# Scaling the window's exponentials on GpSimd instead of VectorE

### Which function is being tuned?

```python
p_c = masked_softmax(jnp.einsum('bghtd,bgnd->bghtn', qblk, k_cmp) * scale, cmask)
o_c = jnp.einsum('bghtn,bgnd->bghtd', p_c.astype(dt), v_cmp)
...
p_s = masked_softmax(s_s.reshape(...), smask)
o_s = jnp.einsum('bghtkp,bgtkpd->bghtd', p_s, vg)
...
p_w = masked_softmax(jnp.einsum('bghtd,bgsd->bghts', qblk, kwin) * scale, wmask)
o_w = jnp.einsum('bghts,bgsd->bghtd', p_w.astype(dt), vwin)
...
return jnp.einsum('bshcd,bshc->bshd', out, g).reshape(B, S, ATTN_DIM)
```

### What was edited?

For each pair, the two multiplications over 640 window keys go from VectorE's queue to GpSimd's, with a semaphore of their own, on which TensorE waits for chunks 4 to 6. GpSimd does those of pairs 0 to 2 ahead of splitting the norms and those of pair 3 behind it. Before VectorE writes new factors for the window, it waits until GpSimd has used the old ones. The two other sets stay on VectorE.

```diff
-    scaled_for = [1, 1, 2, 2, 3, 4, 6]
+    scaled_for = [1, 1, 2, 2, 2, 2, 4]
+    win_scaled_for = {4: 1, 5: 2, 6: 2}
...
+        win_scaled = sem("winscaled")
...
+            def scale_window(j):
+                pool.wait_ge(factor, 3 * j + 3)
+                for g in range(2):
+                    x = PB[:, j % 2, g, at[WIN]:at[WIN] + width[WIN]]
+                    pool.tensor_scalar(x, x, SC[:, WIN, g:g + 1], None, ALU.mult).then_inc(win_scaled, 1)
+
+            scale_window(0)
+            scale_window(1)
+            scale_window(2)
             pool.wait_ge(norms, 1)
             pool.tensor_copy(R_PARTS, R).then_inc(rounded, 1)
...
+            pool.wait_ge(rounded, steps)
+            scale_window(3)
...
-                pe.wait_ge(scaled, 6 * j + scaled_for[k])
+                pe.wait_ge(scaled, 4 * j + scaled_for[k])
+                if k in win_scaled_for:
+                    pe.wait_ge(win_scaled, 2 * j + win_scaled_for[k])
...
                 gate = VT[:, QT, 256:TOKC].rearrange("p (g j c) -> p c j g", g=2, c=3)
+                if j > 0 and WIN in kinds:
+                    dve.wait_ge(win_scaled, 2 * j)
...
                 factors(j, [CMP, WIN])
-                scale(j, WIN)
                 scale(j, CMP)
```

### What does the profiler show before the change?

How to read it: one execution, slowest core, us unless ns; L and a number is a source line. 1 busy time by engine, 2 the same in 40 slices (tenths; PEclk the granted TensorE clock), 3 DMA queues, 4 the chain that set the end, 5 groups by cost and what they waited for, 6 DMA issues and landing times. The chain is left out here.

```text
span 662.7 us, 16151 instructions; the slowest of 8 cores (652.6 to 662.7 us)
## 1 busy us (share of the span) xinstructions
PE 570.7 (86%) x6994; PEld 450.3 (68%) x6994; DVE 401.3 (61%) x649; ACT 287.7 (43%) x441; POOL 131.8 (20%) x106
## 2 busy tenths in 40 slices
PE   3999999999898768977787888787887678999996
PEld 2878788888796355662466777676654456778885
DVE  3861337927418746867664556555424497899994
ACT  5721201011215535654534444444213565878782
POOL 0031211314300010215365454353000000000000
PEclk9999999999999787999879988998899898999999
DMA  8522121112462523000310102011042598699970
GB/s 236 187 63 64 32 53 44 52 44 63 119 206 62 160 88 123 2 1 1 106 57 3 37 4 94 8 66 36 4 160 72 175 303 295 213 317 341 327 260 33
DMA packets 21701, 74.77 MB, mean 113 GB/s; under 512 B 2560, under 2 KB 3456, under 8 KB 21248
## 3 DMA queue, kind: packets, MB, share of 16 engines
q1 hardware_dynamic: 21488, 73.71, 34.8%
q10 hardware_dynamic: 144, 0.04, 0.0%
HBM read 73.21 MB, written 0.52 MB: 111 GB/s over the span
## 5 line engine op out<-in xcount | busy, mean ns | idle before, releaser
L339 PE MATMUL psum<-u,split 128*128 128x512 f32 (+1 forms) x248 | 93.5, 377 | 13.5 <-DVE u L394 10.7
L576 DVE TENSOR_TENSOR last_split<-kept,last_split 128x1024 fp32r<-128x1024 f32 x80 | 93.3, 1219 | 4.0 <-ACT last_split L571 4.0
L340 PE MATMUL psum<-u,split 128*128 128x512 f32 (+1 forms) x248 | 92.3, 372 | 0.0
L341 PE MATMUL psum<-u,split 128*128 128x512 f32 (+1 forms) x248 | 92.2, 372 | 0.0
L571 ACT ACTIVATE last_split<-kept 128x1024 fp32r<-128x1024 f32 x80 | 78.4, 1051 | 0.0
L285 ACT ACTIVATE split<-raw 128x1024 fp32r<-128x1024 f32 x16 | 17.0, 1061 | 117.3 <-PE psum L341 110.9
L269 POOL TENSOR_TENSOR split<-raw,split 128x1024 fp32r<-128x1024 f32 x16 | 40.3, 2523 | 132.5 <-ACT split L285 132.5
L339 PEld LDWEIGHTS psum<-u,split 128*128 128x128 f32 x248 | 47.4, 191 | 23.5 <-DVE u L394 10.7
L583 PE MATMUL psum<-last_split,own_split 128*128 128x512 f32 x144 | 58.7, 408 | 5.1 <-DVE own_split L2208 2.2
L585 PE MATMUL psum<-last_split,own_split 128*128 128x512 f32 x144 | 57.2, 397 | 0.0
L584 PE MATMUL psum<-last_split,own_split 128*128 128x512 f32 x144 | 57.1, 396 | 0.0
(11 more groups left out here) (307 smaller groups left out, 1162.5 us busy)
## 6 DMA issues: line engine op xcount, KB each, us to landing
kept<-w_last SPq DMA_DIRECT2D x80, 512.0 KB, 7.2
raw<-w_first SPq DMA_DIRECT2D x16, 512.0 KB, 4.0
kept<-w_own SPq DMA_DIRECT2D x11, 512.0 KB, 5.7
tiles_rk<-x SPq DMA_DIRECT2D x8, 512.0 KB, 12.1
raw<-w_own SPq DMA_DIRECT2D x4, 512.0 KB, 8.6
kept<-w SPq DMA_DIRECT2D x2, 1024.0 KB, 8.5
attn_tiles<-w_tok SPq DMA_DIRECT2D x1, 1120.0 KB, 9.3
tiles_rk<-w_own SPq DMA_DIRECT2D x2, 512.0 KB, 6.1
```

Source lines behind the costliest of these rows:

```text
L339: pe.matmul(out, W[:, s, 0, c, :], hi_of(U)[:, c, cols], start=c == 0, stop=False)
L340: pe.matmul(out, W[:, s, 0, c, :], lo_of(U)[:, c, cols], start=False, stop=False)
L341: last = pe.matmul(out, W[:, s, 1, c, :], hi_of(U)[:, c, cols], start=False, stop=c == KC - 1)
L576: dve.tensor_tensor(W[:, 1], self.raw[self.raw_slot(u)[0]], W[:, 0].bitcast(F32), ALU.subtract).then_inc(self.split, 1)
```

### How long did it take before?

| | before |
|---|---|
| time, median of 3 runs | 674.19 us (667.85 to 692.24) |
| profiled execution, its own time | 664.9 us |
| profiled execution, span of the slowest core | 662.7 us |
| TensorE (PE) busy | 570.7 us, 86% |
| VectorE (DVE) busy | 401.3 us, 61% |
| ScalarE (ACT) busy | 287.7 us, 43% |
| GpSimd (POOL) busy | 131.8 us, 20% |

### Faster or slower?

Slower: a run takes 1.0% more time than it did.

The changed kernel is slower by 1.0%: the ratio to the kernel before is 1.010, with an interval of 1.0077 to 1.0123, or 6.7 us on 668.55 us. Runs in which the cores of a die show a lower granted clock and a longer time are left out of the ratio but not of the medians. The 674.19 us known before the prediction was the median of three runs, one of which took 692.24 us; with more runs the median of the kernel before is 668.55 us.

The account below looks back on a forecast made before the run. TensorE was taken to bound most of the stretch and VectorE part of it; 2.2 us gained less 1 us for the last pair gave about 1.2 us off 674.19 us, forecast as 672.8 us, range 666 to 680 us.

Parts of the forecast that it names:

- What VectorE gives up: Attention's head pairs: 1.1 us from the second pair's removed scalings, up to 1.1 us from later norm splitting; 2.2 us gained.
- The price of GpSimd's operation: One window scaling of 128x640 on GpSimd: estimated at 0.7 to 1.6 us, likeliest 0.8 us.
- Covered in the first three pairs: Pairs 0 to 2: two GpSimd scalings last some 1.6 us, TensorE needs the first chunk over 2 us after VectorE's operations began.
- 1 us for the last pair behind the seven splitting operations: Last pair: its scaling queues on GpSimd behind seven norm-splitting operations; 1 us taken back from the gain.
- The other side as told: Window scalings take 1.6 us and wait for VectorE; chunks 1 to 2 us late, last pair's 4; some 681 us, no own chance.

### Why was the prediction wrong?

The kernel took 1.0% more (ratio 1.010, interval 1.0077 to 1.0123), where 0.2% less was forecast. The main cause: one scaling of 128x640 takes GpSimd 1.94 us (median; 1.87 us at the least) and the two of a pair 3.8 to 4.3 us, and TensorE, which gets to them 1.4 to 2.2 us after the factors are ready, waits for their end. With no window scaling at all the attention stage took 52.9 us, with one of the two on GpSimd 54.5 us, with both 61.5 us, and before the change 54.9 us.

That the 676.14 us lie within the stated range of 666 to 680 us is luck: the forecast of 672.8 us started from 674.19 us, which is 5.6 us above the median of more runs, and it named the wrong direction. Its sum of 1.2 us would give 673.0 us; the 672.8 us come from rounding to 0.2%.

- **What VectorE gives up: right in sum.** The forecast was that taking two operations of 0.551 us per pair from VectorE, and moving the split of the norms out of the third pair, is worth 2.2 us. With the window scaling left out, and the split as late as in the changed kernel, the stage was 2.0 us shorter than before. How much of it is the work given up and how much the later split was not measured.
- **The price of GpSimd's operation: wrong, and the step that failed.** The forecast took 0.7 to 1.6 us, likeliest 0.8 us, from a copy of 128x1024 in 1.04 us and a two-input operation of 128x512 in 1.28 us. It took for granted that an operation with one tensor input lies between the copy and the two-input operation. It lies above both: 1.94 us, or 3.0 ns for each column, against 1.0 ns for the copy and 2.5 ns for the two-input operation. When the two-input form with the factor repeated replaced it, the same product took 1.25 us.
- **"Covered in the first three pairs": wrong, as a consequence.** The forecast read the room, over 2 us, from the second pair. In the kernel before TensorE came to the first window chunk 1.9, 2.2, 1.4 and 1.4 us after the factors were ready. Two scalings of 0.8 us each, the first of which is enough for that chunk, would by these figures have fitted; a pair of 3.8 us or more doesn't. Per pair, from the first transpose of one pair to that of the next, the kernel before took 10.8, 11.2 and 11.0 us, the changed kernel 12.8, 11.8 and 11.2 us, the one without window scaling 10.7, 10.5 and 9.6 us.
- **1 us for the last pair behind the seven splitting operations: wrong in cause and in size.** GpSimd had finished them and stood idle for 0.47 us until VectorE had the factors. The last pair lost most for another reason: no scores of a next pair come between, and nothing hides the scaling. From its first transpose to the end of its last product it took 12.0 us, against 8.7 us before. With only this pair's window put back on VectorE, the stage took 58.2 us in place of 61.5 us, half of the whole loss.
- **The other side as told:** that a scaling runs at 1.6 us and the chunks come late, for 7 us more than the kernel before, was the mechanism that came true, with the operation dearer still. Two details of it did not: the last pair's two waits came to 2.2 us (0.95 and 1.23 us) and not 4 us, and GpSimd's operation did not stand still while VectorE scaled, but was only drawn out, to 2.37 us at the most. It was named and held unlikely, though the only row that bore on the arithmetic of GpSimd, 1.28 us for 512 columns, spoke for 1.6 us rather than 0.8 us.

Contention between GpSimd and VectorE is a smaller part. With VectorE doing all scalings as before and GpSimd the same work on a scratch tile that nobody waits for, the stage took 56.8 us, 1.9 us over the kernel before and 3.9 us over the kernel with no window scaling, which splits the norms as late; the cost of contention in that kernel lies between the two.

The Trainium skill's page "GPSIMD Engine Reference", in its section on elementwise work, keeps to the rule to use VectorE for elementwise operations; the 1.94 us against 0.55 us here agree.

A lower TensorE clock adds to it. On the profiled core of the changed kernel the granted clock was 0.87 from 293 to 303 us, a mean over its two levels, 2.4 GHz (1.00) and 1.2 GHz, after TensorE had idled for 0.88, 0.95, 1.23 and 0.74 us in the last pair, and the 20 products at its end took 2.03 us in place of 1.31 us. In the kernel before, the last 24 products took 1.53 us on all eight cores. One core of the changed kernel, core 0, kept a granted clock of 1.00 from 268.9 us to the end of the stage at 305.6 us. There the stage took 60.3 us, 5.5 us more than before, and its last pair 11.1 us and not 12.0 us. So about 1.2 us of the 6.7 us, an estimate from this one core against the median of the eight, go with the lower clock. That the waits brought the lower clock is not shown by an experiment of its own.

### What carries over to other kernels?

Price an operation on GpSimd by its own kind and form, not by a copy: measure it once where no row has it. Then set the whole handed-over run, both operations and not one, against the time until the consumer needs it; below that it costs little (one scaling per pair cost at most 1.6 us over four pairs), above it the wait is paid in every pair (the second cost 7.0 us). The last round of a pipeline has nothing to hide behind, so work put on a slower engine should leave it out first. Where whole runs scatter by a per cent, the length of the one stage that changed, over all cores, tells kernels apart that the total can't.

### What did the runs show of the hardware?

- GpSimd multiplied 128x640 by a factor per partition in 1.94 us as an operation with one tensor, and in 1.25 us as an operation with two, the second of them the factor repeated. The form with more inputs was the faster by a third.
- How the two engines get in each other's way depends on that form. Beside the two-input form, VectorE's scalings of 63 columns stood still for all of it (a pair in 2.56 us, ending with GpSimd's pair of 2.47 us); beside the one-input form they took 0.45 us each, far less than GpSimd's 1.9 us, and were 0.25 us in the kernel before. The Trainium skill's page "SBUF — State Buffer", section "two separate sides", says that GpSimd's operation and a two-port operation of VectorE exclude each other for a whole instruction. The two-input run agrees; the one-input runs differ if VectorE's scaling is such an operation, as VectorE got through while GpSimd's operation was under way, and there the measurement decides. Which ports an operation took is in no trace.
- The harm goes both ways: with VectorE scaling all keys beside it, GpSimd's one-input operation took up to 2.37 us, against 1.87 us at the least.
